# The state-space input projected ahead of keys and values, its tables doubled as stacks, and its four quarters moved earlier

### Which function is being tuned?

```python
u = rms_norm(x, norm_mix)                       # x (1, 512, 2048)
q, k, v, qi, ki, wi, s_in, g_a, g_b = jnp.split(u @ w_in, offsets, axis=-1)
y_a = sparse_attention(q, k, v, qi, ki, wi * idx_w_scale, rel_bias)   # top 128 keys by indexer score
y_b = s5_branch(s_in, ...)                      # complex diagonal scan over 512 tokens, GLU
z = sigmoid(g_a) * (y_a @ w_branch_a) + sigmoid(g_b) * (y_b @ w_branch_b)
x = x + z @ w_out
x = x + cross_attention(rms_norm(x, norm_cross), rms_norm(mem, norm_mem), w_q, w_kv, w_o)
x = x + conv_ffn(rms_norm(x, norm_ffn), w_up, conv_w, conv_b, w_down)
return rms_norm(x, norm_final)

# in s5_branch, for each of 32 groups of 64 complex states:
bu = einsum(ug, bbar);  x_t = a * x_(t-1) + bu_t;  y = re(x c) + d_skip * ug
```

### What was edited?

The stream is reordered: "s" comes first, "kv" second. The banks of PSUM, the places of the raw B matrices and of the values move with it. The jobs of the quarters move: turn, past, drive and out of quarter 0 and turn and past of quarter 1 go from "q" into "kv", the later ones by about a stage each. VectorE does the states of quarter 0 between the low parts of kv units 10 and 12 (with unit 11's inside, behind the scans), those of quarter 1 before the queries, those of quarter 3 inside the search for the best keys, behind its ninth step of sixteen. On GpSimd the two kinds of table (powers, turns; real and imaginary) lie stacked, so that one instruction serves both kinds, and what ran over the powers backwards is now read backwards.

```diff
 RING = 6
+AHEAD_KV, STATES_AT = 4, 10
...
-STREAM = ([("kv", ID + IH + 2 * KVH * P)] * KD + [("s", SPLIT)] * (KD // 2) + [("q", WIDE)] * KD
+STREAM = ([("s", SPLIT)] * (KD // 2) + [("kv", ID + IH + 2 * KVH * P)] * KD + [("q", WIDE)] * KD
...
-        b_raw = s_rows[:, 0:2, :]
-        b_t = s_rows[:, 2, :]
-        values = bu[:, :, :, :].rearrange("p n j t -> p (n j t)")
-        chain = [values, vsum[:, :, :, :, :].rearrange("p n j m c -> p (n j m c)")]
+        b_raw = keys_area[:, 0:2 * T].rearrange("p (n c) -> p n c", n=2)
+        b_t = keys_area[:, 2 * T:3 * T]
+        values = acc[:, 0:KVH, :].rearrange("p j t -> p (j t)")
+        chain = [bu[:, :, :, :].rearrange("p n j t -> p (n j t)"), vsum[:, :, :, :, :].rearrange("p n j m c -> p (n j m c)")]
...
-        S_BANK = [5, 3, 4, 0]
+        S_BANK = [0, 1, 2, 3]
+        KV_BANK = [4, 5, 3, 2, 1]
...
             def kv_tile(k):
-                pe.wait_ge(sem("x_lo_done"), k + 1)
                 w = need_parts(AT["kv"] + k)
                 x_all = [a[:, k, :] for a in (x_hi, x_lo)]
                 for j, at in enumerate([0] + [ID + IH + i * P for i in range(2 * KVH)]):
-                    ins = three(bank[j][:, :], [a[:, at:at + P] for a in w], x_all, k == 0, k == KD - 1)
+                    if k == 0 and j >= 2:
+                        pe.wait_ge(sem("s_kept"), j - 1)
+                    ins = three(bank[KV_BANK[j]][:, :], [a[:, at:at + P] for a in w], x_all, k == 0, k == KD - 1)
...
             for u in range(KD // 2):
                 w = need_parts(AT["s"] + u)
                 for i in range(2):
                     k = 2 * u + i
+                    pe.wait_ge(sem("x_lo_done"), k + 1)
                     for j in range(QT):
-                        if k == 0 and free[j]:
-                            pe.wait_ge(sem(free[j][0]), free[j][1])
                         ins = three(bank[S_BANK[j]][:, :], [a[:, k, j * P:(j + 1) * P] for a in (x_hi, x_lo)],
                                     [a[:, i * SSM:(i + 1) * SSM] for a in w], k == 0, k == KD - 1)
                 ins.then_inc(sem("units_done"), 1)
-                if u == 0:
-                    for j in range(KVH):
-                        turn(f"values{j}", values[:, j * T:(j + 1) * T], QT)
-                if u == 2:
+                if u == KD // 2 - 3:
                     bias_rows()
                 if u == KD // 2 - 2:
-                    pe.wait_ge(sem("s5_padded"), 1)
-                    for name, src in (("b_re", bb_re), ("b_im", bb_im)):
-                        turn(name, src, SB)
+                    sums_of_squares()
             def turn_s():
@@ -569,25 +559,38 @@
                 turn("s_in", s_last, SB)
-            def q_ready(s):
-                pe.wait_ge(sem("keys_kept"), s + 1)
-                if s == 0:
-                    pe.wait_ge(sem("s_kept"), 1)
-            run("q", AT["q"], KD, 1, T, window_set, left, ready=q_ready,
-                side={0: [s5_turn(0)], 1: [turn_s, s5_past(0)], 2: [s5_drive(0)], 3: [turn_wi], 12: [s5_out(0)],
-                      13: [s5_turn(1)], 15: [s5_past(1)]})
+            def turn_b():
+                pe.wait_ge(sem("s5_padded"), 1)
+                for name, src in (("b_re", bb_re), ("b_im", bb_im)):
+                    turn(name, src, SB)
+            kv_jobs = {1: [turn_s], 2: [turn_b], 3: [s5_turn(0)], 4: [s5_past(0)], 5: [s5_drive(0)], 13: [s5_out(0)],
+                       14: [s5_turn(1)], 15: [s5_past(1)]}
+            for k in range(KD):
+                kv_tile(k)
+                for job in kv_jobs.get(k, ()):
+                    job()
+            def turn_values():
+                for j in range(KVH):
+                    pe.wait_ge(sem("values_kept"), j + 1)
+                    turn(f"values{j}", values[:, j * T:(j + 1) * T], QT)
+            pe.wait_ge(sem("values_kept"), KVH)
+            pe.wait_ge(sem("s_kept"), QT)
+            run("q", AT["q"], KD, 1, T, window_set, left, side={0: [turn_values], 1: [s5_drive(1)], 3: [turn_wi], 15: [s5_out(1), s5_turn(2)]})
+            pe.wait_ge(sem("keys_kept"), 1 + KVH)
             idx = [dots(s, r) for s in range(SETS) for r in range(G)]
             run("ga", AT["ga"], KD, 1, T, window_set, right,
-                side={2: [s5_drive(1)], 6: idx[0:2], 7: idx[2:4], 8: [s5_out(1), s5_turn(2)], 9: [s5_past(2)] + idx[4:6],
-                      10: idx[6:8], 11: idx[8:10], 12: idx[10:12], 13: [s5_drive(2), add_heads]})
+                side={0: [s5_past(2)], 2: [s5_drive(2)], 6: idx[0:2], 7: idx[2:4], 8: idx[4:6], 9: idx[6:8], 10: idx[8:10],
+                      11: idx[10:12], 13: [add_heads, s5_out(2), s5_turn(3)], 14: [s5_past(3)]})
             for s in range(SETS):
                 pe.wait_ge(sem(f"q_rows{s}"), 1)
             run("gb", AT["gb"], KD, 1, T, window_set, left,
-                side={1: [s5_out(2), s5_turn(3)], 2: [s5_past(3)], 8: [s5_drive(3)], 9: [spread_mask(0), spread_mask(1)],
-                      10: [spread_mask(2)], 12: [logits(0), logits(1)], 14: [s5_out(3), turn_prob(0), logits(2)],
+                side={0: [s5_drive(3)], 9: [spread_mask(0), spread_mask(1)],
+                      10: [spread_mask(2)], 11: [s5_out(3)], 12: [logits(0), logits(1)], 14: [turn_prob(0), logits(2)],
...
-                split_low(AT["kv"] + k)
+                if k % 2 == 0:
+                    split_low(AT["s"] + k // 2)
...
+            dve.wait_ge(sem("s5_in"), 16 * 6)
+            b = filled(dve, "bias_near")
+            read(nc.vector.tensor_copy(bias_row[:, 0:T], b[0:HEADS, :]), "bias_near")
+            b = filled(dve, "bias_far")
+            read(nc.vector.tensor_copy(bias_row[:, T:SPAN], b[0:HEADS, 0:P]), "bias_far")
             v, t = (a[:, 0:T + QT + SETS] for a in chain)
             b = filled(dve, "norm_along")
             read(nc.vector.tensor_scalar(v[:, 0:T], b[:, :], 1.0 / D, EPS, ALU.mult, ALU.add), "norm_along")
@@ -878,25 +887,8 @@
             copied(dve, "norm_down")
             inverse_root(norm[:, :], v, t, "norm_done", 1)
-            for u in range(2):
-                split_low(AT["s"] + u)
-            used(dve, "kv")
-            mult(kit[0:ID, :], bank[0][0:ID, :], norm[0:ID, 0:T]).then_inc(sem("keys_kept"), 1)
-            w = slice(ID, ID + IH)
-            mult(wi_t[w, :], bank[0][w, FIRST:T], norm[w, FIRST:T]).then_inc(sem("wi_kept"), 1)
-            for j in range(KVH):
-                mult(values[:, j * T:(j + 1) * T], bank[1 + KVH + j][:, :], norm[:, 0:T]).then_inc(sem("values_kept"), 1)
-            for j in range(KVH):
-                nc.vector.scalar_tensor_tensor(out=kt[:, j, :], in0=bank[1 + j][:, :], scalar=QS, in1=norm[:, 0:T], op0=ALU.mult,
-                                               op1=ALU.mult).then_inc(sem("keys_kept"), 1)
-            for u in range(2, 4):
-                split_low(AT["s"] + u)
-            b = filled(dve, "bias_near")
-            read(nc.vector.tensor_copy(bias_row[:, 0:T], b[0:HEADS, :]), "bias_near")
-            b = filled(dve, "bias_far")
-            read(nc.vector.tensor_copy(bias_row[:, T:SPAN], b[0:HEADS, 0:P]), "bias_far")
+            for k in range(AHEAD_KV):
+                split_low(AT["kv"] + k)
...
+            def states(q, between=lambda: None):
...
+                between()
...
+            for k in range(AHEAD_KV + 1, KD):
+                if k != STATES_AT + 1:
+                    split_low(AT["kv"] + k)
+                if k == STATES_AT:
+                    states(0, lambda: split_low(AT["kv"] + STATES_AT + 1))
+            keep_y(0)
+            used(dve, "kv")
+            for j in range(KVH):
+                mult(values[:, j * T:(j + 1) * T], bank[KV_BANK[1 + KVH + j]][:, :], norm[:, 0:T]).then_inc(sem("values_kept"), 1)
+            w = slice(ID, ID + IH)
+            mult(kit[0:ID, :], bank[KV_BANK[0]][0:ID, :], norm[0:ID, 0:T]).then_inc(sem("keys_kept"), 1)
+            mult(wi_t[w, :], bank[KV_BANK[0]][w, FIRST:T], norm[w, FIRST:T]).then_inc(sem("wi_kept"), 1)
+            for j in range(KVH):
+                nc.vector.scalar_tensor_tensor(out=kt[:, j, :], in0=bank[KV_BANK[1 + j]][:, :], scalar=QS, in1=norm[:, 0:T],
+                                               op0=ALU.mult, op1=ALU.mult).then_inc(sem("keys_kept"), 1)
+            step(nc.vector.memset(qi[:, :, :, :], 0.0))
...
+            states(1)
+            keep_y(1)
...
+                if i == 8:
+                    states(3)
...
-                split_high(AT["kv"] + k)
+                if k % 2 == 0:
+                    split_high(AT["s"] + k // 2)
...
+            for k in range(AHEAD_KV):
+                split_high(AT["kv"] + k)
             used(act, "s")
             act.wait_ge(sem("norm_done"), 1)
             for j in reversed(range(QT)):
                 copy(s_last if j == PRE else s_rows[:, j, :], bank[S_BANK[j]][:, :], rcol[j]).then_inc(sem("s_kept"), 1)
+            def turn_b(_):
+                for n, name in enumerate(("b_re", "b_im")):
```

(154 more changed lines are left out.)

54 lines of the change are left out of this document (21 added, 33 removed).

### What did one profiled run look like?

One profiled execution on the slowest core, in us unless ns is written; L12 is line 12 of the kernel. 1 busy time (PEld: TensorE's weight loads), 2 busy tenths in 40 slices (PEclk: granted clock), 3 DMA queues, 4 the chain that ended last, 5 costly groups with the idle time before them and its releaser, 6 DMA issues.

```text
span 906.0 us, 15169 instructions; the slowest of 8 cores (890.2 to 906.0 us)
## 1 busy us (share of the span) xinstructions
PE 796.1 (88%) x6688; PEld 352.5 (39%) x6688; DVE 299.9 (33%) x467; ACT 145.2 (16%) x243; POOL 244.0 (27%) x407
## 2 busy tenths in 40 slices
PE   5999999798999999989997799999999888565674
PEld 4787762333333358843336333333332233111111
DVE  5883407528279655420102110311303032000001
ACT  5551123011220154220001110000000000000001
POOL 1788948566657000000000000302213032000000
PEclk9999999897888788999999899999999999999999
DMA  9633789996477746989999999999999999999995
GB/s 263 190 119 100 187 268 283 363 335 219 147 251 253 238 137 204 317 289 328 339 341 331 329 344 337 337 328 339 335 341 324 334 339 340 335 326 344 338 339 179
DMA packets 42553, 257.95 MB, mean 285 GB/s; under 512 B 5032, under 2 KB 5032, under 8 KB 14712
## 3 DMA queue, kind: packets, MB, share of 16 engines
q1 hardware_dynamic: 41040, 252.45, 84.1%
q10 hardware_dynamic: 1064, 3.41, 1.6%
q0 software_dynamic: 384, 1.13, 0.4%
HBM read 255.66 MB, written 1.18 MB: 284 GB/s over the span
## 4 chain that ended last, share of the span: by engine, by line
PE 58%; DMA 26%; DVE 8%; POOL 4%; issue 3%; ACT 1%; SPq 0%; DVEq 0%; ACTq 0%; POOLq 0%
PE bank L347 56%; DMA s_area<-wstream 7%; DMA ring<-wstream 7%; DMA x_area<-wstream 4%; DMA keys_area<-wstream 4%; DMA late<-wstream 4%; POOL s_area L1527 2%; DVE s_area L781 2%; PE bank L384 2%; POOL state L1527 1%; DVE s_area L787 1%; DVE s_area L784 1%; DVE acc L1019 0%; DVE ring_parts L816 0%; DVE late L781 0%
## 5 line engine op out<-in xcount | busy, mean ns | idle before, releaser
L347 PE MATMUL bank<-ring,window 128*32 128x512 f32 x1032 | 131.6, 656 | 3.6 <-DMA ring<-wstream 2.7
L1527 POOL TENSOR_TENSOR relu<-late,par 128x1024 f32<-128x1024 f32 (+1 forms) x6 | 16.3, 2714 | 427.0 <-DVE late L791 427.0
L1527 POOL TENSOR_TENSOR s_area<-s_area 128x512 f32<-128x512 f32 (+9 forms) x132 | 114.4, 867 | 44.4 <-DVE s_area L984 20.9
L347 PE MATMUL bank<-ring,acc 128*32 128x512 f32 x840 | 92.7, 593 | 2.3 <-DMA ring<-wstream 2.1
L347 PE MATMUL bank<-x_area_parts,ring_parts 128*128 128x256 f32 (+1 forms) x352 | 80.6, 348 | 14.5 <-DVE late_parts L784 12.1
L347 PE MATMUL bank<-s_area,acc 128*32 128x512 f32 (+1 forms) x936 | 90.0, 538 | 2.9 <-DMA s_area<-wstream 2.4
L347 PEld LDWEIGHTS bank<-ring,window 128*32 128x32 f32 x1032 | 34.5, 118 | 89.5 <-issue 83.5
L347 PE MATMUL bank<-ring_parts,x_area_parts 128*128 128x512 f32 x224 | 66.6, 403 | 1.6 <-DVE s_area L781 1.1
L347 PEld LDWEIGHTS bank<-x_area_parts,ring_parts 128*128 128x128 f32 x352 | 56.3, 197 | 25.8 <-issue 12.3
L787 DVE TENSOR_TENSOR s_rows<-s_rows,bank 128x512 f32<-128x512 f32 x8 | 5.5, 686 | 176.4 <-PE bank L347 176.3
L1217 DVE TENSOR_SCALAR late<-bank,small 128x512 f32<-128x512 f32 (+1 forms) x6 | 4.2, 706 | 159.8 <-PE bank L347 159.8
(11 more groups left out here) (254 smaller groups left out, 912.0 us busy)
## 6 DMA issues: line engine op xcount, KB each, us to landing
ring<-wstream SPq DMA_DIRECT2D x103, 1024.0 KB, 19.7
s_area<-wstream SPq DMA_DIRECT2D x54, 1024.0 KB, 29.5
x_area<-wstream SPq DMA_DIRECT2D x30, 1024.0 KB, 26.4
late<-wstream SPq DMA_DIRECT2D x20, 1024.0 KB, 30.7
ring<-wstream SPq DMA_DIRECT2D x24, 512.0 KB, 3.8
keys_area<-wstream SPq DMA_DIRECT2D x10, 1024.0 KB, 32.2
ring<-wstream SPq DMA_DIRECT2D x16, 296.0 KB, 8.7
late<-xt SPq DMA_DIRECT2D x16, 256.0 KB, 10.9
```

The source lines that it names most:

```text
L347: return nc.tensor.matmul(out_, lhs, rhs, start=start, stop=stop)
L1527: return nc.gpsimd.tensor_tensor(out_, a, b, op)
```

### How long did it take before?

| | before |
|---|---|
| time, median of 3 runs | 913.21 us (912.64 to 915.1) |
| profiled execution: span of the slowest core (core 3) | 906.0 us |
| spans of the other cores | 890.2 to 902.6 us |
| busy: TensorE, VectorE, ScalarE, GpSimd | 796.1, 299.9, 145.2, 244.0 us |
| 25 to 125 us: TensorE busy in each 25 us, DMA share | 23.7 to 24.5 us, 0.40 to 0.73 |
| 125 to 200 us: DMA share | 1.00, 1.01, 0.99 |
| 200 to 350 us: TensorE busy of 150 us, granted clock | 146.0 us, 0.77 to 0.81 |
| 400 to 500 us: DMA share | 1.00, 1.00 |
| TensorE's waits from 120 to 260 us, all together | 11.9 us |

### What happened to the run time?

Slower: a run takes 1.8% more time than it did.

The change made the kernel slower. Its five runs took 922.72 to 939.84 us, median 936.14; the kernel before took 912.64 to 915.1 us, median 913.43. The ratio is 1.0177 with a 95% interval of 1.0099 to 1.0254, which is 913.4 * 1.0177 = 930 us. It is taken over the runs in which no die stood out as longer at a lower clock (for the change 922.72 and 936.14 us), so it is not the ratio of the medians. Measured again beside the last experiment it was 1.0243 (1.0150 to 1.0335): 930.11 us against 913.25 us.

What follows compares the result with a forecast made beforehand. TensorE, by work and side-chain waits, was taken to set the pace up to about 350 us, the stream behind that. Added waits 4 + 10 + 8 minus 13 gave about 9 us slower, 922 us, range 905 to 935.

Steps and rivals of the forecast that it cites:

- The stall at kv tile 11: In "kv", tile 11's low part waits for GpSimd's sum and quarter 0's states up to the scans: about 10 us added.
- The mask: In the search, quarter 3's states wait for GpSimd and delay the mask: a stall of 5 to 14 us, taken as 8.
- The norm between the two projections: Between "s" and "kv", VectorE's 8.1 us norm chain is only partly covered: TensorE waits some 4 us.
- The removed waits: 4.6 us for quarter 0's states in "q" and most of 7 us between 120 and 260 us go: about 11 us gained.
- The other side of the forecast: Quicker GpSimd and TensorE's later arrival hide both stalls, removed waits remain gains: 905 us; chance of faster 0.25.
- The clock: Small jobs move from a stretch at clock 0.8 into one at 1.0: perhaps 2 us gained.

Runs made afterwards that it cites:

- the last experiment: The changed kernel with states of quarters 0 and 3 late and out jobs of quarters 0 and 2 late: 909.91 us against 913.25 us for the kernel before.
- the first four experiments: Changed kernel with quarter 0's states late 925.08 us, quarter 3's 922.82, both 915.51, only order and tables kept 917.04; kernel before 907.98 us.

### Why was the prediction right in direction and short in size?

The forecast was a slower kernel, 922 us in a range of 905 to 935, from three added waits (4 us at the norm, 10 us at a tile of keys and values, 8 us for the mask) against 13 us gained by waits that go and jobs at a better clock. The measured ratio, 1.0177 (1.0099 to 1.0254), is 930 us, and the median of the runs, 936 us, lies just over the range: 16 to 23 us slower where 9 were forecast. The change was slower, and by about twice as much.

**The main cause.** VectorE works in the order of its program, and two pieces of it, the states of quarter 0 and of quarter 3, were put ahead of work that TensorE needs while their own input still stood with GpSimd. VectorE stood for 12.9 us before the low part of kv unit 11 and for 13.2 us in the middle of the search for the best keys, and TensorE waited 10.2 us for the one and 12.7 us for the other. An out job put right behind the states of quarter 2 waited 5.7 us more. On the two cores that kept the full clock for most of this time in both kernels, TensorE's waits ahead of the memory stage rose from 33.4 to 53.7 us and from 35.4 to 51.6 us, and that stage ended 21.3 and 22.9 us later. Moving the states of quarter 3 behind the mask took 9.6 us off the kernel, moving those of quarter 0 later 7.3 us, each with the other already moved and on the same chip.

**The stall at kv tile 11, forecast at 10 us: right.** The chain through GpSimd's sum and VectorE's states was set against the six tiles that TensorE had to do meanwhile, with the durations of another quarter in the trace before. It measured 10.2 us: from the end of the past's matmuls (93.8 us) the low part of tile 11 took until 127.1 us, and TensorE had work until 116.9 us. The way to it was to ask, for the moved piece, what it waits for in its new place, and not how long it takes.

**The mask, forecast at 5 to 14 us and entered as 8: mis-sized.** It measured 12.7 us on the slowest core. The forecast started from a mask that was ready 6 us before TensorE wanted it. That was read on a core at clock 0.81, and part of it was TensorE's own spreading of the mask, so the mask was ready 5.0 us ahead there (at 297.1 us, spread from 302.1 us). On cores 0 and 1, at the full clock, TensorE was already waiting for the mask before the change, 0.6 and 1.4 us. The spreading before, on core 3 and on core 0:

```profile
302.12 1.34 PE L347 MATMUL bank<-acc,par 32*128 32x512 f32 x4
...
293.59 1.20 PE L347 MATMUL bank<-acc,par 32*128 32x512 f32 x4 [0.61 <-DVE acc L787]
```

After the change the wait was 12.7 or 12.8 us on the six cores at the full clock, and 4.7 and 6.9 us on the two cores at 0.81. So the forecast of 8 fits cores at the low clock. The states inside the search took 10 us and not the 15 forecast, since GpSimd stood still beside them; turns and past of quarter 3 took 27.6 us on GpSimd (263.1 to 290.7 us) where 25 were forecast.

**The norm between the two projections, forecast at 4 us: a little high.** TensorE waited 2.4 us for the first low part of the weights of keys and values.

**The removed waits, forecast at 11 us: too high.** On the slowest core the old wait for quarter 0 (4.6 us) and those around the index scores went, but TensorE's waits for the stream rose from 2.7 to 6.5 us, and one of the same kind came back at the out job of quarter 2, 5.7 us: of 11.9 us nothing was gained. On core 0, at the full clock, 20.0 us of such waits became 11.4. This step failed together with the mask's size: a wait for states was counted as gone where it had only been given another place. With the states of quarters 0 and 3 already late, putting the out jobs of quarters 0 and 2 later took their waits from 9.5 to 0.5 us together.

**What the sum left out.** At the start TensorE waited 16.2 us instead of 12.1 us for low parts of x. Its first matmul came at 12.3 us instead of 10.8 us, since the first weights are now a unit of 512 KB with a split of 1,024 columns instead of 592; a second wait for x grew from 1.3 to 3.9 us, for which no run separates a cause. With all jobs of the quarters at their old places, the order and the tables alone were 1.0101 (1.0085 to 1.0117) of the kernel before, and "q" began 7.8 us later. Nor did the sum have the half clock behind a wait, 2 to 3 us behind each of the two long ones.

**The sum again, on core 0:** the waits of the first 100 us grew by 6.0 us (forecast 4), the two stalls were 10.2 and 12.7 us (forecast 10 and 8), and of the other waits 8.6 us went (forecast 11). That is 20.3 us of added waits where 11 were forecast, or 9 with the 2 us for the clock. About half of the miss is the mask, a quarter each the waits that stayed and those at the start.

**The other side of the forecast**, 905 us if both stalls were hidden, was not met by the change. It shows what the design holds: with the states and the out jobs late, cores at a mean clock of 0.975 or more took 864.7 to 876.8 us, against 879.4 to 892.1 us for such cores of the kernel before. But the kernel as a whole was no different with certainty (909.9 us, 890.6 to 947.0, against 913.3 us), and in these runs other cores ran at the lower clock. How much of the gain of such a schedule the lower clock takes back stays open.

**The clock.** The forecast gave 2 us to jobs that move from a stretch at clock 0.8 into one at 1.0. On the slowest core the stretch itself moved: before, it ran at 0.74 to 0.81 from 200 to 350 us; after, at 1.00 there but for the waits, and at 0.73 to 0.83 from 450 to 600 us. So its waits ahead of the memory stage rose by 28 us (25.9 to 53.8 us), but that stage ended only 8.1 us later (392.0 to 400.1 us), some 13 us less than on core 0; behind it the same work took 514.0 us before and 520.8 us after. Which core is the slowest, and how much of the loss it shows, depends on where this stretch falls.

### What carries over to other kernels?

When a piece of work is moved ahead in the program of an engine that works in order, work out when its input is there in the new place, from the producer's durations; if that is later than the engine gets to it, everything behind it inherits the wait. A wait that a plan removes must be looked for at every consumer of the same result, as here at the out jobs. A slack that was read on a core at a lower clock shrinks or is gone at the full one. And read landmarks inside the trace on cores at the same clock where whole times scatter by more than the effect.

### What did the runs show of the hardware?

The granted clock of 0.81 came and went by pairs of cores in the first two profiles, and was no property of a stage. In the profile of the kernel before, cores 0 and 1 had 1.00 from 275 to 350 us while cores 2 and 3 had 0.78 to 0.81; in that of the change, all eight had stretches of 100 us or more at 0.81, on cores 0, 1, 4 and 5 between 525 and 675 us, on cores 2 and 3 between 450 and 600 us, on cores 6 and 7 between 325 and 425 us. On the chip of the first four experiments, cores 0 to 3, a whole die, ran at 0.81 from about 575 to 875 us in all four profiles, and cores 4 to 7 mostly at 0.81 to 0.88. In the runs of the variant with the states and the out jobs late, whose slowest cores took 890.6 to 947.0 us, the cores at a mean clock near 0.98 took 864.7 to 876.8 us and those near 0.81 took 932.1 to 945.2 us: the same program, some 65 us apart. The Trainium skill tells in "TensorE: Matmul & The Clock Gate", Part 1, of a peak-current limiter that takes a whole die to 13/16 of the clock when three or more of its cores run dense matmuls. The level agrees (13/16 is 0.8125, and the rows show 0.81); that it takes the whole die at once does on the chip of the first four experiments, and does not in the two profiles first named, where pairs of cores of one die stood at 1.00 and 0.81 at the same time; here the measurement decides.

VectorE was slower while GpSimd worked. Two multiplications of 128x512 fp32 took 2.89 us while GpSimd ran its own chain of such instructions, and 1.42 us while it stood still, in the same profile; the states up to the end of the scans took 12.1 us with GpSimd at work for most of them, and 7.2 us without it (290.8 to 298.0 us).

The tables took 11 instructions a level and kind before and 11 a level for both kinds after, on GpSimd. GpSimd had 81 instructions and 24 us less to do, but no run took the tables by themselves, so what they are worth alone was not measured.
